# First stage of an encoder: tile loads on ScalarE's queue, PSUM copies shared, three squares behind the splits

## What was changed

- The x tiles are loaded through ScalarE's queue, with the weights of unit 0 between tile 4 and tile 5; the meta tile stays on SyncE's queue and goes ahead of the small rows. Tiles are taken in the order 1, 2, 3, 0, 4 to 8.
- `xst` moves from the place of `xh` and `xl` to that of `tabs` and `y`.
- For the last five tiles ScalarE copies one of the two PSUM banks and VectorE the other.
- ScalarE's squares of the last three tiles stand behind the eight high halves.
- SyncE loads unit 1 once tile 8 has landed, and the tables once all squares and all transposes are done; unit 2 still follows the tables.
- GpSimd splits unit 1 only when seven low halves are written.
- The cosine table counts on the tables' semaphore.

```diff
@@ -65,6 +65,7 @@
     return (0, TOK, m) if meta and m < N_META else (N_META, SEQ, m)


+TILE_ORDER = (1, 2, 3, 0, 4, 5, 6, 7, 8)
 ROUNDS = ((1, 2, 3, 4), (5, 6, 7, 8))
 V_BANK = (5, 6, 5, 6, 7)
 V_ROUNDS = ((1, 2, 3, 4), (5, 6, 7, 8), (0,))
@@ -120,7 +121,7 @@
         e_c = o_c + 1484 + 72 + 432 + 32


-        xst = at("xst", [P, 9, 1024], F32, o_x)
+        xst = at("xst", [P, 9, 1024], F32, o_d)
         sqx = at("sqx", [P, 1024], F32, o_t + 2 * row)
         dgx = at("dgx", [P, 9, P], F32, o_t)
         srow = at("srow", [P, P], F32, o_d + 15 * row)
@@ -233,7 +234,6 @@
         s_rows = sem("small_rows_loaded")
         s_x = [sem(f"x_tile_loaded{i}") for i in range(9)]
         s_tab = sem("dft_tables_loaded")
-        s_cos = sem("cos_loaded")
         s_msk = sem("masks_loaded")


@@ -246,6 +246,7 @@
         z_free = sem("out_free")
         t_rdy = sem("in_transposed")
         t_dve = sem("in_copied_dve")
+        t_act = sem("in_copied_act")
         g_rdy = sem("small_transposed")
         g_cp = sem("small_copied")
         g_lb = sem("lower_bound_steps")
@@ -554,16 +555,12 @@

         @block.sync
         def _(sp):
-            x_rows = x[0]
             nc.sync.dma_start(ident[:], identity).then_inc(s_const, 16)
+            nc.sync.dma_start(xst[0:N_META, 0, :], meta).then_inc(s_x[0], 16)
             small_rows = ((mix_gain, 0, 16), (mlp_gain, 16, 16), (final_gain, 32, 8), (o_gain, 40, 8),
                           (q_gain, 48, 1), (k_gain, 49, 1), (lb_logits, 50, 32))
             for src, r0, n in small_rows:
                 nc.sync.dma_start(srow[r0:r0 + n, :], src).then_inc(s_rows, 16)
-            nc.sync.dma_start(xst[0:N_META, 0, :], meta).then_inc(s_x[0], 16)
-            for i in range(1, 9):
-                nc.sync.dma_start(xst[:, i, :], x_rows[(i - 1) * P:i * P, :]).then_inc(s_x[i], 16)
-
             def load(unit, slot, dst, src, first=False):

                 if not first:
@@ -582,10 +579,16 @@

             v_in = ab_w_in.rearrange("(k p) n -> p k n", p=P)
             for j, col in enumerate(AB_COLS):
+                if j == 0:
+                    continue
+                if j == 1:
+                    sp.wait_ge(s_x[8], 16)
                 load(U_MIX0 + j, j % 2, k8, v_in[:, :, col * P:(col + 1) * P], first=j < 2)
                 if j == 1:
                     nc.sync.dma_start(dftf[:], dft_feat).then_inc(s_tab, 16)
                     nc.sync.dma_start(sint[:], sin_tab).then_inc(s_tab, 16)
+                    sp.wait_ge(x_sq, 9)
+                    sp.wait_ge(t_rdy, 18)
                     for c in range(2):
                         nc.sync.dma_start(tabs[0:DN, c, 0:4, :], dft_tok[c, 0:4 * DN].rearrange("(j p) m -> p j m", p=DN)).then_inc(s_tab, 16)
                         nc.sync.dma_start(tabs[0:HALF + 1 - 4 * DN, c, 4, :], dft_tok[c, 4 * DN:HALF + 1]).then_inc(s_tab, 16)
@@ -768,8 +771,9 @@
                 nc.gpsimd.tensor_tensor(wsp[:, slot, 1, :], raw[:, slot, :], wsp[:, slot, 0, :], ALU.subtract).then_inc(w_split, 1)

             pool.wait_ge(v_init, 1)
-            for u in range(2):
-                split(u, u % 2, 16, first=True)
+            split(0, 0, 16, first=True)
+            pool.wait_ge(n_lo, KT - 1)
+            split(1, 1, 16, first=True)
             with pool.Fori(1, U_OUT0 // 2) as i:
                 for slot in range(2):
                     split(i * 2 + slot, slot, i * 16 + 16)
@@ -855,22 +859,45 @@
         @block.scalar
         def _(act):
             A = nc.scalar.activation
-
+            x_rows = x[0]
+            for i in range(1, 9):
+                nc.scalar.dma_start(xst[:, i, :], x_rows[(i - 1) * P:i * P, :]).then_inc(s_x[i], 16)
+                if i == 4:
+                    nc.scalar.dma_start(raw[:, 0, :].rearrange("p (k n) -> p k n", k=KT),
+                                        ab_w_in.rearrange("(k p) n -> p k n", p=P)[:, :, AB_COLS[0] * P:(AB_COLS[0] + 1) * P]).then_inc(w_land[0], 16)

             act.wait_ge(v_init, 1)
-            for i in range(9):
+
+            def tile_squares(a):
+
+                i = TILE_ORDER[a]
                 n = in_block(i)[1]
                 act.wait_ge(s_x[i], 16)
-                if i:
-                    act.wait_ge(x_sq, i)
+                if a:
+                    act.wait_ge(x_sq, a)
                 A(sqx[0:n, :], xst[0:n, i, :], ACT.Square, accum_out=stat[0:n, 0, i:i + 1]).then_inc(x_sq, 1)

+            def tile_copy(a):
+
+                t0, n = in_block(TILE_ORDER[a])
+                act.wait_ge(t_rdy, 2 * a + 2)
+                A(h[:, 4:8, t0:t0 + n], ps[:, (2 * a + 1) % 8, :].rearrange("p (k t) -> p k t", k=4)[:, :, 0:n], ACT.Copy).then_inc(t_act, 1)
+
+            for a in range(4):
+                tile_squares(a)
+            for a in range(4, 9):
+                tile_copy(a)
+                if a < 6:
+                    tile_squares(a)
+
             def first_high(k):
-                act.wait_ge(t_dve, 18)
+                act.wait_ge(t_dve, 13)
+                if k >= 4:
+                    act.wait_ge(t_act, 5)
+                A(xh[:, k, :], h[:, k, :], ACT.Copy, scale=small[:, NORM_COL[0] + k:NORM_COL[0] + k + 1]).then_inc(n_hi, 1)
+
+            def first_norm():
                 act.wait_ge(x_sq, 9)
-                A(xh[:, k, :], h[:, k, :], ACT.Copy, scale=small[:, NORM_COL[0] + k:NORM_COL[0] + k + 1]).then_inc(n_hi, 1)
-
-            def first_norm():
                 A(stat[:, 0, :], stat[:, 0, :], ACT.Sqrt, bias=eps[:, :], scale=1.0 / D_MODEL).then_inc(n_sd, 1)
                 for c in range(3):
                     act.wait_ge(n_bc, c + 1)
@@ -907,9 +934,11 @@

             for k in range(KT):
                 first_high(k)
+            for a in range(6, 9):
+                tile_squares(a)
             first_norm()

-            nc.scalar.dma_start(cost[:], cos_tab).then_inc(s_cos, 16)
+            nc.scalar.dma_start(cost[:], cos_tab).then_inc(s_tab, 16)


             for j in range(5):
@@ -1401,13 +1430,14 @@
             V.memset(h[:, :, TOK:T], 0.0)
             V.memset(rms[:, TOK:T], 1.0)

-            dve.wait_ge(g_rdy, 1)
-            V.tensor_copy(small[:, :], ps[:, 7, 0:SROWS]).then_inc(g_cp, 1)
-            for i in range(9):
+            for a, i in enumerate(TILE_ORDER):
                 t0, n = in_block(i)
-                for half in range(2):
-                    dve.wait_ge(t_rdy, 2 * i + half + 1)
-                    V.tensor_copy(h[:, 4 * half:4 * half + 4, t0:t0 + n], ps[:, (2 * i + half) % 8, :].rearrange("p (k t) -> p k t", k=4)[:, :, 0:n]).then_inc(t_dve, 1)
+                if a == 3:
+                    dve.wait_ge(g_rdy, 1)
+                    V.tensor_copy(small[:, :], ps[:, 7, 0:SROWS]).then_inc(g_cp, 1)
+                for half in range(2 if a < 4 else 1):
+                    dve.wait_ge(t_rdy, 2 * a + half + 1)
+                    V.tensor_copy(h[:, 4 * half:4 * half + 4, t0:t0 + n], ps[:, (2 * a + half) % 8, :].rearrange("p (k t) -> p k t", k=4)[:, :, 0:n]).then_inc(t_dve, 1)

             def first_low(k):
                 dve.wait_ge(n_hi, k + 1)
@@ -1454,7 +1484,8 @@
                 V.memset(ps[:, 2, CB - PAD:CB], 0.0)
                 V.memset(ps[:, 5, CB - PAD:CB], 0.0)

-            dve.wait_ge(t_dve, 18)
+            dve.wait_ge(t_dve, 13)
+            dve.wait_ge(t_act, 5)
             clear_pads()
             for k in range(KT):
                 first_low(k)
@@ -1494,8 +1525,7 @@
                 V.memset(y[:, 6 + ft, TOK:T], 0.0).then_inc(f_y, 1)


-            dve.wait_ge(s_cos, 16)
-            dve.wait_ge(s_tab, 96)
+            dve.wait_ge(s_tab, 112)
             def col_of(jj):
                 return tmp[:, jj % 2, :], small[:, (KG if jj < 2 else QG):(KG if jj < 2 else QG) + 1]

@@ -2138,23 +2168,30 @@


             pe.wait_ge(s_const, 16)
-            pe.wait_ge(s_rows, 112)
-            nc.tensor.transpose(ps[:, 7, 0:SROWS], srow[0:SROWS, :], ident[0:SROWS, 0:SROWS]).then_inc(g_rdy, 1)
-            for i in range(9):
+            for a, i in enumerate(TILE_ORDER):
                 t0, n = in_block(i)
+                if a == 3:
+                    pe.wait_ge(s_rows, 112)
+                    nc.tensor.transpose(ps[:, 7, 0:SROWS], srow[0:SROWS, :], ident[0:SROWS, 0:SROWS]).then_inc(g_rdy, 1)
                 pe.wait_ge(s_x[i], 16)
                 for half in range(2):
-                    g = 2 * i + half
+                    g = 2 * a + half
                     if g == 7:
                         pe.wait_ge(g_cp, 1)
-                    if g >= 8:
-
-                        pe.wait_ge(t_dve, g - 7)
+                    if a >= 4:
+
+                        if a < 8:
+                            pe.wait_ge(t_dve, g - 7)
+                        elif half == 0:
+                            pe.wait_ge(t_dve, 9)
+                        else:
+                            pe.wait_ge(t_act, 1)
                     for k in range(4):
```

(27 more changed lines are left out.)

## The program it belongs to

```python
def rms_norm(x, gain):
    xf = x.astype(jnp.float32)
    y = xf * lax.rsqrt(jnp.mean(xf * xf, axis=-1, keepdims=True) + EPS)
    return (y * gain.astype(jnp.float32)).astype(x.dtype)

def fourier_attention_mixer(h, w_in, q_gain, k_gain, w_out, cos, sin):
    z = h @ w_in                                   # 1024 -> 1536 columns
    u, q, k, v = jnp.split(z, [D_FOURIER, D_FOURIER + D_ATTN, D_FOURIER + D_ATTN + D_KV], axis=-1)
    y_f = fourier_mix(u)
    ...

    h = jnp.concatenate([meta, x], axis=1)         # 16 + 1024 tokens, 1024 wide
    for layer in range(DEPTH):
        hn = rms_norm(h, mix_norm_gain[layer])
        if layer % 2 == 0:
            h = h + fourier_attention_mixer(hn, ab_w_in[j], ...)
```

## Baseline

| what | value |
|---|---|
| time, median of 3 (lowest to highest) | 2558.77 us (2556.15 to 2560.2) |
| the profiled execution's own time / its span | 2556.97 us / 2555.2 us |
| busy PE / DVE / POOL / ACT | 98% / 73% / 57% / 41% |
| chain that ended last: PE / DVE / ACT | 88% / 7% / 2% |
| granted TensorE clock, 15 to 20, 20 to 25, 25 to 30, 30 to 35 us | 1.00, 0.57, 0.50, 0.91 |

### Its profile

The page is one execution under the profiler, slowest core; times in us unless marked ns, Lnnn a source line. Parts: engine busy times, 40 slices in busy tenths (PEclk is TensorE's granted clock), DMA queues, the critical chain, the costliest instruction groups (busy, mean ns, idle before and its releaser), DMA issues.

```text
span 2555.2 us, 46497 instructions
## 1 busy us (share of the span) xinstructions
PE 2514.6 (98%) x18795; PEld 2277.3 (89%) x18795; DVE 1868.1 (73%) x2176; ACT 1035.9 (41%) x1712; POOL 1464.8 (57%) x842
## 2 busy tenths in 40 slices
PE   7999999999999999999999999999999999999998
PEld 7998999999999999999888888888787888888877
DVE  5398887577777777786776776877577776877776
ACT  3115775243333533334344345345333333453333
POOL 3234554448888888863322222324346888899881
PEclk9999999999999999999999999999999999999999
DMA  5010000124444635323111111111212444553422
GB/s 171 25 42 9 0 0 17 42 67 146 146 141 140 234 138 184 126 99 102 43 35 34 34 35 35 35 35 48 86 50 104 141 148 164 194 206 120 169 103 79
DMA packets 179812, 237.94 MB, mean 93 GB/s; under 512 B 9778, under 2 KB 118660, under 8 KB 179622
## 3 DMA queue, kind: packets, MB, share of 16 engines
q1 hardware_dynamic: 165078, 204.08, 24.0%
q10 hardware_dynamic: 14544, 31.15, 3.2%
HBM read 170.80 MB, written 64.40 MB: 92 GB/s over the span
## 4 chain that ended last, share of the span: by engine, by line
PE 88%; DVE 7%; ACT 2%; issue 1%; POOL 1%; DMA 0%; SPq 0%; ACTq 0%; DVEq 0%; POOLq 0%
PE ps L2167 32%; PE ps L2457 11%; PE ps L2500 10%; PE ps L2454 5%; PE ps L2455 5%; PE ps L2497 5%; PE ps L2498 5%; PE ps L2362 3%; PE ps L2326 3%; PE ps L2311 2%; PE ps L2573 2%; PE ps L2539 1%; DVE kk L2008 1%; PE ps L2256 1%; PE ps L2611 1%
## 5 line engine op out<-in xcount | busy, mean ns | idle before, releaser
L2167 PE MATMUL ps<-xh,wsp 128*128 128x348 f32 (+2 forms) x2624 | 623.0, 358 | 7.5 <-POOL wsp L768 6.3
L766 POOL TENSOR_TENSOR wsp<-raw,ones 128x1024 fp32r<-128x1024 f32 x78 | 156.0, 2000 | 708.7 <-PE ps L2167 672.6
L2167 PEld LDWEIGHTS ps<-xh,wsp 128*128 128x128 f32 x2624 | 450.1, 189 | 52.7 <-issue 9.2
L805 POOL TENSOR_TENSOR wop<-sw,wop 128x512 fp32r<-128x512 f32 x196 | 303.2, 1559 | 71.4 <-ACT wop L1054 71.3
L2167 PE MATMUL ps<-xl,wsp 128*128 128x348 f32 (+2 forms) x1312 | 334.1, 352 | 0.0
L805 POOL TENSOR_TENSOR wop<-raw,wop 128x512 fp32r<-128x512 f32 x168 | 275.7, 1641 | 90.5 <-ACT wop L1054 88.7
L1054 ACT ACTIVATE wop<-sw 128x512 fp32r<-128x512 f32 x196 | 123.5, 630 | 334.6 <-POOL sw L795 199.8
L2167 PEld LDWEIGHTS ps<-xl,wsp 128*128 128x128 f32 x1312 | 232.3, 189 | 24.3
L2500 PE MATMUL ps<-oph,wop 128*128 128x512 f32 x784 | 245.9, 394 | 0.7 <-POOL wop L805 0.7
L768 POOL TENSOR_TENSOR wsp<-raw,wsp 128x1024 fp32r<-128x1024 f32 x78 | 209.1, 2681 | 6.1
L2497 PE MATMUL ps<-oph,wop 128*128 128x260 f32 x784 | 205.5, 283 | 2.1 <-ACT acc L1097 1.3
(11 more groups left out here) (349 smaller groups left out, 6365.3 us busy)
## 6 DMA issues: line engine op xcount, KB each, us to landing
raw<-in_w SPq DMA_DIRECT2D x128, 512.0 KB, 4.0
opf<-hidden_operands SPq DMA_DIRECT2D x49, 520.0 KB, 6.2
opf<-hidden_operands SPq DMA_DIRECT2D x49, 512.0 KB, 6.0
raw<-in_c_w_in SPq DMA_DIRECT2D x40, 512.0 KB, 3.9
hidden_operands<-part SPq DMA_DIRECT2D x41, 260.0 KB, 4.3
hidden_operands<-part SPq DMA_DIRECT2D x41, 256.0 KB, 4.3
hidden_operands<-hid ACTq DMA_DIRECT2D x28, 260.0 KB, 2.0
hidden_operands<-hid ACTq DMA_DIRECT2D x28, 256.0 KB, 2.0
```

The lines of the kernel that those rows point to most:

```text
L766: nc.gpsimd.tensor_tensor(wsp[:, slot, 0, :], raw[:, slot, :], one, ALU.mult).then_inc(w_high, 1)
L805: nc.gpsimd.tensor_tensor(operand(g, 1), a, operand(g, 0), ALU.subtract).then_inc(t_low, 1)
L2167: ins = M(ps[:, 3 * s + c, 0:n], w(a, k), b(k)[:, c0:c0 + n], start=(k == first and a == 0 and b is xa), stop=(k == last and a == 1))
```

## Timing with the edit

The kernel now needs 0.53% more time.

The changed kernel takes 2570.55 us (median of 6, 2569.05 to 2572.7) against 2557.68 us before, measured beside it: ratio 1.0053, interval 1.0042 to 1.0063. It is 0.5% slower, 12.9 us by the medians. The profiled execution has a span of 2569.0 us, 13.8 us over the one before.

The account below looks back on a forecast made before the run. TensorE bounded first by the weight split and x's low halves, then its own rate; despite 6 us gained early, the third unit starts 7 us later, plus up to 3 at half clock: 7 to 10 lost, 2568 us, range 2560 to 2573.

Parts of the forecast that it names:

- The path: At the head: tables wait for the last three squares, the third unit's weights queue behind them, and TensorE idles until their split.
- The loss itself: Third unit starts near 60.5 us, 7 us later than before, plus up to 3 us at half clock: 7 to 10 us.
- the time that the third unit's weights spend in the queue: From first table issue, about 30.4 us, to landing near 56; before 30 us, some 4 us of it older loads.
- The gain at the head: First weights land among the tiles, second split waits; second unit ends near 47 us instead of 53.4, alone gaining 6 us.
- The tails of the tables: In the load queue ahead of the third unit's weights: 101 rows, 211 kB each, about 8.5 us a tail, two 17.
- The half clock: At the third unit's start, after TensorE has idled some 13 us, it runs at half clock, costing up to 3 us more.
- None is given back later: Later stages, fed by the third unit's products, give back none of the 7 to 10 us lost.

## Looking back

### Why the prediction was right

The forecast was slower, 2568 us in a range of 2560 to 2573. Measured were 2570.55 us, against 2557.68 for the kernel before. The path was forecast rightly. The loss itself, put at 7 to 10 us, came out at 12.9: one term of the sum, the time that the third unit's weights spend in the queue, was too small.

**The main cause.** The change makes SyncE issue the DFT tables only when all nine tiles have been squared and transposed, since the tile buffer now lies where the tables go, and it puts the last three squares behind the eight high halves. The tables are thus issued at 29.67 us instead of 18.24, and the third unit's weights, next in the same queue, are there at 58.9 us instead of 48.1. TensorE idles 15.07 us and starts the third unit at 63.34 us instead of 53.5. Two runs show this from both sides: the kernel before with only the table issue held back to 30.5 us takes 2570.74 us, like the changed one, and the changed kernel with only the third unit's weights loaded ahead of the tables takes 2551.3 us, against 2556.88 before.

**The gain at the head was forecast at 6 us and measured 5.2.** The first product starts at 20.21 us for 25.13, and the second unit ends at 48.3 for 53.5. The low halves gained by being clear of GpSimd's splits. On VectorE one took 1.29 to 3.41 us before and 1.30 to 1.31 after, with no change in its instruction (count, then shortest, median and longest in ns, before and after):

```profile
L1414 DVE SCALAR_TENSOR_TENSOR xl<-h,small,xh x8: 1294/1300/3409, 21.5 to 35.9; 128x1044 fp32r<-128x1044 f32 x8
...
L1444 DVE SCALAR_TENSOR_TENSOR xl<-h,small,xh x8: 1298/1301/1306, 18.8 to 27.3; 128x1044 fp32r<-128x1044 f32 x8
```

The 5 us are worth nothing as long as the third unit waits for its weights. With that wait gone, by loading these weights ahead of the tables or by cutting the tables' tails, the time falls 5.6 and 5.4 us below the kernel before. The late split of the second unit's weights cost nothing, as TensorE had no wait for it.

**The tails of the tables were forecast at 8.5 us each and are the larger part of the queue.** Each of the two tables ends in a separate load of 101 rows, its tail. Such a tail, 211 kB, runs at about 25 GB/s with 0.07 of the DMA engines' time busy, that is one engine of sixteen. With each tail cut into 96 and 5 rows, in the same order, the weights are there 12.5 us after the first table issue instead of 29.3, so that the two tails cost 16.8 us, 8.4 each; that kernel takes 2551.47 us. (The difference holds about 1 us that is the cosine table's and not the tails', as said below, so the close agreement with 8.5 is in part luck.) The trace of the changed kernel also shows how a tail holds up the load behind it: of the 16 completion signals that the third unit's weights give, 15 have come by 51.67 us, and the last comes at 58.81, 1.5 us behind the end of the second tail (57.31). This fits a last part that stood behind the tail on the same engine. The Trainium skill, page DMA: Bandwidth & Descriptors, section "Why a DMA increments its semaphore by 16 and not by 1", says that a DMA is spread over the largest number of engines up to 16 that divides the slowest dimension on both sides. By that rule 101 rows go through 1 engine, 105 through 15 and 96 through 16. The trace agrees for 101, with the busy share of 0.07, and for 96, where the stretches at 25 GB/s are gone; for 105 the trace shows only that nearly all engines were busy (0.92).

**The term that was mis-sized: how long the queue lasts when it starts late.** Before, 30 us passed between the first table issue and the landing of the weights. The prediction took 4 us off, as older loads that would no longer be ahead, and so put the landing near 56 us. The queue took 29.3 us again (29.67 us to 58.98, where the split of the weights begins), and 29.1 us with only the tables held back in the kernel before. The landing 3 us behind the forecast is what made the third unit start 2.8 us later than the 60.5 us forecast, and about the 2.5 us between the point forecast and the measured time.

The completion signals recorded in the traces show two causes. First, the older loads were worth less than 4 us. The first tail was done 17.0 us behind the first table issue before (at 35.25 us) and 15.4 us after (at 45.03 us), which is 1.6 us. Second, the cosine table now comes in between. ScalarE issued it when the weights had all but landed, and now issues it among the tables (timelines, before and after):

```profile
47.82 0.38 ACTq L912 DMA_DIRECT2D cost<-in_cos_tab  x1
...
42.61 0.34 ACTq L941 DMA_DIRECT2D cost<-in_cos_tab  x1
```

From the end of the first tail to the end of the second 12.3 us pass, against 11.2 before. The changed kernel with the last three squares back ahead of the high halves has neither in the way (its cosine table is issued at 45.94 us and lands behind the weights), and its queue takes 27.9 us. No run moved the cosine table alone.

**The half clock was forecast at up to 3 us and cost 2.0.** After 15 us without products TensorE's granted clock is 0.50 of full speed (1.2 GHz) from 63 to 67 us and 0.99 from 67 on; the third unit takes 13.45 us, against 11.42 before. With the last three squares ahead of the high halves TensorE waits 2.22 us, and the unit takes 11.68 us.

**None is given back later, as forecast.** The fourth unit starts 11.9 us late (81.16 us for 69.26), the medians differ by 12.9 us and the two profiled executions by 13.8. Some 0.7 us of the rest lie near 220 us, where ten products take 2.38 us instead of 1.65; why, and where the rest lies, was not followed.

**How much the place of the squares counts.** With the last three squares back ahead of the high halves, the tables are issued at 21.57 us, the first product starts 3.9 us later (24.09), and the time is 2558.36 us, not told apart from the kernel before (ratio 1.0008, 0.9998 to 1.0017). So putting them back takes away 12.2 us (2570.55 less 2558.36). TensorE still waits 2.22 us for the third unit's weights there. What that form would take with another order of loads or with the tails cut was not run.

### What to carry to other kernels

When a buffer moves, ask which load now has to wait for it, and then what stands behind that load in its queue: here a load that nobody needed before 59 us held back one that was needed at 48. Put loads in the order in which they are needed, above all ahead of a load that waits for a condition. A gain on an engine counts only up to the next wait that something else ends, so look for that wait in the profile before, even where it costs nothing there.

### What was not expected of the hardware

- A load of 211 kB with 101 rows is some 8.4 us at its 25 GB/s, and holds up the load of 512 KB behind it: 15 of that load's 16 completion signals came by 51.67 us, the last at 58.81. The same rows as 96 and 5 left no such stretch. In the DMA view such a load is seen as a bandwidth of 23 to 26 GB/s at a busy share of 0.07.
- The size of the contention between VectorE and GpSimd. VectorE's low-half instruction, with two operands from SBUF, took up to 3.41 us while GpSimd's splits ran and 1.30 us alone. In turn a GpSimd split instruction took 2.89 us when it began beside the last low half, and 1.89 us alone. The Trainium skill, page SBUF — State Buffer, section "SBUF: two separate sides", says that such a VectorE instruction and a GpSimd instruction that reads SBUF share a pair of ports, which one of them holds for its whole length. The two traces agree with that by these times; no run here tried the two engines by themselves.
